# Weights of the MLP in rows of 8 KB with a gap between two, for the casting copies from memory to memory

### What is the reference?

```python
# x_prompt (8, 2048, 1024), x_sample (128, 8, 1024), all f32
for l in range(DEPTH):                                   # DEPTH = 1
    hp = rmsnorm(xp, norm_mix_w[l])
    mp, sr_p, sh_p = mixer(hp, ..., w_in[l], ..., w_out[l])   # retention + HGRN2, then o @ w_out
    ...                                                  # the same for xs, with its states
    xp = xp + mp
    hp = rmsnorm(xp, norm_ffn_w[l])
    xp = xp + jnp.square(jax.nn.relu(hp @ w_up[l])) @ w_down[l]   # 1024 -> 4096 -> 1024
y_prompt = rmsnorm(xp, final_norm_w)                     # and y_sample, and the four states
```

### What does the change do?

The three weight tensors get rows of 2048 f32 elements (8 KB) with 64 unused elements (256 bytes) behind each, and the casting transfers read the rows without the gaps. What is written is the same, as runs of 2048 bf16 elements (4 KB). The host lays the weights out so.

```diff
+ROW = 2048
+GAP = 64
...
-    w_out = din("w_out", [128, 8, D])
-    w_up = din("w_up", [8, 128, 8, 512])
-    w_down = din("w_down", [8, 128, 4, D])
+    w_out = din("w_out", [128, 4, ROW + GAP])
+    w_up = din("w_up", [8, 128, 2, ROW + GAP])
+    w_down = din("w_down", [8, 128, 2, ROW + GAP])
...
             def stage(n):
                 if n < 8:
-                    g.dma_start(out=wu_s[n], in_=w_up[n]).then_inc(d_stu, 16)
+                    g.dma_start(out=wu_s[n].rearrange("p (a k) n -> p a (k n)", a=2), in_=w_up[n, :, :, 0:ROW]).then_inc(d_stu, 16)
                 elif n == 8:
-                    g.dma_start(out=wo_s, in_=w_out).then_inc(d_sto, 16)
+                    g.dma_start(out=wo_s.rearrange("p (a k) n -> p a (k n)", a=4), in_=w_out[:, :, 0:ROW]).then_inc(d_sto, 16)
                 elif n < 17:
-                    g.dma_start(out=wd_s[n - 9], in_=w_down[n - 9]).then_inc(d_std, 16)
+                    g.dma_start(out=wd_s[n - 9].rearrange("p (a f) n -> p a (f n)", a=2), in_=w_down[n - 9, :, :, 0:ROW]).then_inc(d_std, 16)
...
+    apart = lambda w, a: np.ascontiguousarray(np.pad(w.reshape(w.shape[:-2] + (a, ROW)), [(0, 0)] * (w.ndim - 1) + [(0, GAP)]))
```

More of the change, by code:

```diff
@@ L1502 @@
         "w_in": np.ascontiguousarray(asf(w_in)[0].reshape(8, 128, 8, 512).transpose(2, 1, 0, 3)),
-        "w_out": np.ascontiguousarray(asf(w_out)[0].reshape(8, 128, D).transpose(1, 0, 2)),
-        "w_up": np.ascontiguousarray(asf(w_up)[0].reshape(8, 128, 8, 512).transpose(2, 1, 0, 3)),
-        "w_down": np.ascontiguousarray(asf(w_down)[0].reshape(8, 4, 128, D).transpose(0, 2, 1, 3)),
+        "w_out": apart(asf(w_out)[0].reshape(8, 128, D).transpose(1, 0, 2), 4),
+        "w_up": apart(asf(w_up)[0].reshape(8, 128, 8, 512).transpose(2, 1, 0, 3), 2),
+        "w_down": apart(asf(w_down)[0].reshape(8, 4, 128, D).transpose(0, 2, 1, 3), 2),
         "nmixT": np.ascontiguousarray(asf(norm_mix_w)[0].reshape(8, 128).T),
```

### What does the profiler show before the change?

The page is one execution under the profiler, slowest core; times in us unless marked ns, Lnnn a source line. Parts: engine busy times, 40 slices in busy tenths (PEclk is TensorE's granted clock), DMA queues, the critical chain, the costliest instruction groups (busy, mean ns, idle before and its releaser), DMA issues.

```text
span 989.0 us, 19956 instructions; the slowest of 8 cores (978.1 to 989.0 us)
## 1 busy us (share of the span) xinstructions
PE 892.0 (90%) x6959; PEld 541.9 (55%) x6959; DVE 450.4 (46%) x676; ACT 434.6 (44%) x776; POOL 284.3 (29%) x305
## 2 busy tenths in 40 slices
PE   0569988988999999799999999999989998899996
PEld 0427656766676776355446545654445444544762
DVE  3467765856667877511224113311344215632512
ACT  2226765856678867432115222421355125322321
POOL 0014543644444644222003200310145103620220
PEclk9769999999999999899999999999999999999999
DMA  8971999899940003947447934896479985996692
GB/s 264 337 260 30 131 116 132 116 113 127 130 98 23 24 3 132 331 142 269 144 164 242 301 133 168 246 311 229 170 224 285 281 275 157 270 303 208 231 316 113
DMA packets 60484, 186.62 MB, mean 189 GB/s; under 512 B 4386, under 2 KB 38306, under 8 KB 45220
## 3 DMA queue, kind: packets, MB, share of 16 engines
q1 hardware_dynamic: 59540, 166.47, 52.4%
q0 software_dynamic: 848, 18.88, 16.5%
HBM read 186.38 MB, written 36.70 MB: 226 GB/s over the span
## 4 chain that ended last, share of the span: by engine, by line
PE 70%; DMA 11%; issue 7%; ACT 5%; DVE 4%; POOL 1%; SPq 1%; DVEq 0%; ACTq 0%; POOLq 0%
PE ps L889 24%; PE ps L869 19%; PE ps L610 11%; DMA wf<-w_in 6%; PE ps L786 6%; PE ps L614 5%; DMA shs<-S0f 3%; DMA srs<-S0f 2%; POOL Sr L517 1%; ACT hT L1216 1%; DVE rt L1008 1%; PE ps L801 1%; ACT sq L1392 1%; DVE rt L1009 1%; DVE win L940 1%
## 5 line engine op out<-in xcount | busy, mean ns | idle before, releaser
L869 PE MATMUL ps<-h2T,wring 128*128 128x384 bf16 (+1 forms) x1536 | 247.9, 322 | 1.6 <-ACT h2T L1375 1.6
L889 PE MATMUL ps<-wring,aT 128*128 128x512 bf16 x1088 | 239.6, 379 | 0.0
L869 PEld LDWEIGHTS ps<-h2T,wring 128*128 128x128 bf16 x1536 | 150.9, 99 | 90.6 <-issue 8.1
L585 POOL TENSOR_TENSOR aT<-rl 128x384 bf16<-128x384 f32 (+1 forms) x96 | 80.3, 836 | 388.9 <-ACT rl L1384 388.5
L889 PEld LDWEIGHTS ps<-wring,aT 128*128 128x128 bf16 x1088 | 106.1, 98 | 126.1 <-issue 0.2
L610 PE MATMUL ps<-hT,win 128*128 128x128 bf16 x2176 | 142.8, 227 | 34.2 <-ACT hT L1216 13.4
L1384 ACT ACTIVATE rl<-ps 128x384 f32<-128x384 f32 (+1 forms) x192 | 89.9, 473 | 165.3 <-PE ps L869 164.8
L610 PEld LDWEIGHTS ps<-hT,win 128*128 128x128 bf16 x2176 | 133.7, 102 | 42.1 <-issue 41.4
L614 PE MATMUL ps<-win,hT 128*128 128x512 bf16 x544 | 134.4, 392 | 12.2 <-DVE win L940 12.2
L1131 DVE TENSOR_TENSOR aT<-rl 128x384 bf16<-128x384 f32 (+1 forms) x96 | 62.6, 660 | 121.2 <-ACT rl L1384 121.0
L614 PEld LDWEIGHTS ps<-win,hT 128*128 128x128 bf16 x544 | 50.7, 100 | 72.8 <-issue 20.3
(11 more groups left out here) (125 smaller groups left out, 1058.3 us busy)
## 6 DMA issues: line engine op xcount, KB each, us to landing
wring<-wu_s SPq DMA_DIRECT2D x48, 1024.0 KB, 5.2
wring<-wd_s SPq DMA_DIRECT2D x48, 1024.0 KB, 10.2
wf<-w_in SPq DMA_DIRECT2D x16, 1024.0 KB, 10.9
xt<-x SPq DMA_DIRECT2D x17, 512.0 KB, 12.3
Xb<-x SPq DMA_DIRECT2D x17, 512.0 KB, 9.5
y<-Xb SPq DMA_DIRECT2D x17, 512.0 KB, 8.2
wu_s<-w_up POOLq DMA_DIRECT2D x8, 1024.0 KB, 20.6
wd_s<-w_down POOLq DMA_DIRECT2D x8, 1024.0 KB, 26.3
```

The lines of the kernel that those rows point to most:

```text
L585: g.tensor_tensor(out=aT[:, f, 0:n], in0=rl[m % 4][:, 0:n], in1=rl[m % 4][:, 0:n], op=ALU.mult).then_inc(g_aT, 1)
L869: mm = pe.matmul(ps[bank][:, 0:n], lhsT=wup[w % NR][:, kc, (f % 4) * 128:(f % 4 + 1) * 128], rhs=h2T[:, kc, 0:n], start=kc == 0, stop=kc == 7)
L889: mm = pe.matmul(ps[2 * l + half], lhsT=aT[:, 4 * q + f, l * 128:(l + 1) * 128], rhs=wdn[w % NR][:, f, half * 512:(half + 1) * 512], start ...
```

### How long did it take before?

| What | Value |
|---|---|
| Time, median of 3 runs | 996.09 us (994.53 to 1115.03) |
| Profiled execution, its own time | 990.55 us |
| Its span, slowest core (of 978.1 to 989.0 us) | 989.0 us |
| TensorE matmuls busy | 892.0 us (90%) |
| VectorE, ScalarE, GpSimd busy | 46%, 44%, 29% |
| GpSimd's casting copies issued, first and last | 95.3 us and 269.5 us |
| First scratch load to the ring (`wu_s`), first of `wd_s` | 391.0 us, 437.9 us |
| Time of `wout`'s load from `wo_s` | issued at 384.0 us |

### Did it help?

Change in run time: -0.61%.

With the weights in gapped rows the kernel takes 988.86 us (median) against 995.75 us before. The ratio is 0.9939, with a 95% interval of 0.9919 to 0.9959: about 6 us faster, which is clear of the noise but far from 2%.

A forecast was written before the change was run, and what follows sets the result against it. TensorE was taken to set the mixer's pace while the copies run, with about 23 us lost there. It counted 20 back, 2 or 3 left for stalls, then took 996 less 21 for 975 us, range 967 to 991.

The forecast's parts named there:

- The copies' results are not waited for, and cost only what shares the engines.: Mixer: copies' results are first read at 384 us, after the last issue at 269.5; sharing 16 DMA engines loses about 23 us.
- TensorE's idle "issue" time is a late instruction fetch.: Mixer beside the copies: 4.15 us of TensorE idle with operands ready, read as instructions fetched late behind a copy packet.
- A packet holds an engine for about 0.6 us in place of 3.1, so fetches slip in between and most of the 23 us comes back.: Mixer, 95.3 to 269.5 us: 4 KB runs shorten each packet's hold, winning back 20 of about 23 us lost.
- A load of `xt` waits for one of the copies' packets with each of its own.: Mixer: 512 KB in some eight packets per engine lands in 21.8 us, as if each waited for a 3.1 us copy packet.
- GpSimd has room for more descriptors.: GpSimd's copy issue: more descriptors to write, but it idles 3.09 us behind two copies.
- The slow outcome of 1025 us: Recurrence and first scratch loads wait for slower copies or issue, some 2 us a copy, late MLP; over 2% slower: 0.06.
- The MLP stays as it is.: MLP stage behind the mixer: claimed unchanged by the new layout.

### Why was the prediction right in its direction and three times too large?

It said 975 us, 21 us faster; the kernel takes 988.9 us, 6 us less than before by the ratio, 6.9 by the medians.

**The main cause of the outcome.** The copies from memory to memory cost the kernel time because they are issued two behind each tile of the mixer, 2 MB written that keep the DMA engines 91% busy in the nine tiles beside them before and 97% after (slowest cores). TensorE's instructions come over those engines in packets of 16 KB, 256 records each, and such a fetch waits in that backlog. The change left the backlog as it was and only cut the pieces in it from 32 KB to 4 KB. TensorE stops when it is 256 records, 9.4 us, beyond a fixed record of its queue and the next packet has not landed; without copies a fetch starts 1 to 2 us behind that record on the mean. Beside the copies that mean went from about 8.6 to 7.5 us, so TensorE's stops became shorter and hardly fewer: 44 to 42 on the eight cores, 16.1 to 12.0 us a core. Nine tiles went from 193.0 to 188.0 us, where 169.8 are possible, and the MLP behind them starts 4.7 us earlier; that is the gain, as far as it was located. With the backlog itself taken away (one copy issued behind each tile) nine tiles took 169.8 us on every core without a stop, with 4 KB and with 32 KB pieces alike. But the copies then ran on into the loads at the head of the MLP, and the kernel took 982.7 us with 4 KB pieces and 995.9, no less than before, with 32 KB. With the late copies (those of `w_down`) left out as well, and `w_up` read in their place, it took 972.4 and 972.0 us, against 996.6 to 1000.4 before on that chip.

Point by point:

- *The copies' results are not waited for, and cost only what shares the engines.* Right: without the backlog nine tiles took 23 us less, the loss that was read from the tiles, and with the late copies left out as well some 26 us came back at the end.
- *TensorE's idle "issue" time is a late instruction fetch.* Right, and now shown by the records: a 16 KB packet of the instruction queue lands 0.8 to 1.5 us before TensorE goes on. A stop also costs clock, which the prediction had seen in one tile (0.93): of the 21 us that nine tiles lose after the change on the slowest core, 6.7 are longer busy time (174.22 us, against 167.54 without stops) at a granted clock of 0.96 in place of 1.00.
- *A packet holds an engine for about 0.6 us in place of 3.1, so fetches slip in between and most of the 23 us comes back.* This is the step that failed, in its "so": 5 us came back in the nine tiles, where it counted 20 (and then took 21 off). The piece did shrink (4.6 us to 0.51 us by the records; the 22 KB and 3.1 us of the prediction were a mean over data pieces of 32 KB and tiny records of 4 bytes). But a fetch does not wait for one piece. In the time for which it is late an engine can, by these durations, work through some 2 pieces of 32 KB (8.6 us) or 15 of 4 KB (7.5 us). With the pieces cut to 1 KB, at 0.16 us each on the mean, a fetch was 7.8 us late, some 49 pieces, and the kernel took 991.2 us, no less than with 4 KB. The wait hardly moves with the size of a piece over a range of 32 to 1. Nor did it fall when each copy was cut in two (8.0 us).
- *A load of `xt` waits for one of the copies' packets with each of its own.* Its landing fell from 21.8 to 13.3 us, where the rule of the prediction gives some 5. The evidence that seemed to carry the model, eight packets and 21.8 us, fits a wait in a backlog as well; without a backlog `xt` landed in 3.6 us.
- *GpSimd has room for more descriptors.* Right: an issue of a `w_up` copy takes 0.58 us in place of 0.52, and GpSimd still idles for 3.0 us behind two of them. The slow outcome of 1025 us did not come, and its terms do not give that time: 2 us for each of 17 copies are 34 us on 996 before any late start.
- *The MLP stays as it is.* It starts 4.7 us earlier on the mean of the cores. In the one pair of profiles the mean end is only 0.8 us earlier, as the two blocks with state transfers took 3.9 us longer; but the profiled execution of the kernel before was a quick one. Over the timed runs the mean of the eight cores' spans was 987.7 to 993.4 us before (26 runs, on two other chips) and 980.3 to 982.9 after (4 runs), some 8 us less. That gives no sign that the MLP takes a part back, though the chips differ.

The Trainium skill, on the page "DMA: Bandwidth & Descriptors" in "Queues, rings and completion order", says that an engine changes between its queues only after a whole packet of several descriptors (the pieces of this text), some 9 to 17 and at most 64. For runs of 4 KB that agrees with about 15 pieces, and it would be why a smaller piece does not let a fetch in sooner. The 49 pieces of 1 KB lie within its ceiling but beyond its typical number, and the 2 pieces of 32 KB lie below it. Why the wait stayed when copies were halved no run here explains, and what sets it inside an engine stays open. What is shown is that it goes when the backlog goes; whether by the shorter queue or by the lower load of the engines was not tried apart.

### What carries over to other kernels?

A transfer that nobody waits for still costs time if it keeps the DMA queues full, for instruction fetches run on the same engines (here 23 us in nine tiles); ask how long the queue stays non-empty, not only how large its packets are. Where TensorE stops with "issue" at the same place of the program again and again, look for a packet of the instruction queue that lands just before it goes on, and issue background copies with gaps between them, but so that they end before the loads of the next stage: here the same 17 copies, issued one by one, won 23 us in the mixer and lost 8 (4 KB) to 21 (32 KB) of them again by the start of the MLP. Count the clock behind each stop as well as the stop. A model of a queue that explains one latency (a wait of one packet) should be tried on a second transfer before 20 us are built on it.

### What did the runs show of the hardware that was not expected?

TensorE's fetches have little room in a stage of small matmuls: 256 records of its queue, 9.4 us here, while the mean delay beside a full queue is about 8.6 us. A stop of a few us costs more than itself, for the granted clock falls to 0.50 (1.2 GHz) behind many of them: 7 of the 23 us lost in nine tiles before are longer busy time. At equal bytes and equal issue times the size of the pieces mattered most where loads that are waited for met the copies: with one copy behind each tile the MLP began at 402.8 us with 4 KB pieces and at 415.8 us with 32 KB pieces, a difference of 13 us, whereas it was 4.7 us with two behind each tile. The kernels' times agree (982.7 and 995.9 us). What makes this difference inside the engines was not tried.
